# Attention products in 64x64 tiles, and the first token block of the second phase placed into the first, in a hybrid encoder layer on 8 cores

## The edit

Attention: the blocks are cut into halves of 64 keys, each with the 192 queries that its band can reach, and each product uses 64 rows and 64 columns of TensorE. Scores of the two halves go to PSUM partitions 0 to 63 and 64 to 127; a group's exp and table product cover 2x384 columns in place of 2x512. Values and sums become separate 64-column products, in two passes over a block: in each pass one key half makes values and the other makes sums, and both halves change places in the other. The sums then lie on the same partitions as the values, so that the logarithm and the last product take one instruction each in place of two.

Phases: the wait for all of phase one is gone. Buffers of phase two are placed one by one over those of phase one that are done earlier, loads of w_down follow the first gate products, and the load, squares, mixing, LN1 and transposes of block 0 are tokens in phase one's list, the mixing from step 3 of attention's last stretch on. LN1's gain and bias of block 0, and LN2's of the last block, are applied by VectorE. The first token tile and k weights are loaded in two halves, its k products all start with the first half, and tile 1 is interleaved with tile 0. Loads of x, w_in and w_gu take rows of 2 KB.

```diff
-NXT, NST, NPT, NV, NYST = 3, 6, 5, 4, 3
+NXT, NST, NPT, NV, NYST = 3, 6, 6, 4, 3
-RATE, HOLD = 1.45, 10
+RATE, HOLD = 1.5, 30
+LEAD, PER = 3, 3
...
+    def first_steps(self):
+        ps = [len(self.prods) + j for j in range(4)]
+        for half in range(2):
+            for j in range(4):
+                if half == 0:
+                    self.prods.append(("k",) + XSEQ[0] + (j, 0, j))
+                self.tl.append(("mm", ps[j], half))
...
+                if i == NSEQ - 3 and k == 0:
+                    self.tl.append(("p2", ("al", 0)))
...
+                if i == NSEQ - 1 and k == 6:
+                    self.tl.append(("p2", ("lnp1",)))
+                    self.tl.append(("p2", ("xl2", 0, 2)))
+                    self.tl.append(("p2", ("sq", 0)))
...
-        while self.attn_step():
+        sched = {}
+        for k, t in self.lead:
+            sched.setdefault(k, []).append(("p2", t))
+        k = 0
+        while self.attn_step() or k <= max(sched):
+            self.tl += sched.get(k, [])
...
+        self.lead.append((LEAD, ("done1",)))
+        self.lead.append((LEAD, ("ssq", 0)))
+        for tt in range(4):
+            k = LEAD + 1 + PER * tt
+            for half in range(2):
+                order.append((k + 2 * half, ("mix", 0, tt, half)))
+            order.append((k + 3, ("ap1", 0, tt)))
+            order.append((k + 5, ("cast", 0, tt)))
+            order.append((k + 6, ("tr", 0, tt)))
...
+def attn_pieces(i):
+    bi, bb = divmod(i, 4)
+    ui, blk, di, m = attn_block(bi)
+    if di == 0:
+        k0 = HALO + 512 * m - 64
+        if bb:
+            return [[(k0 + 128 * bb + 64 * half, bb, 0, 192, 128 * (bb - 1) + 64 * half)] for half in range(2)]
+        return [[(k0 + 512, 4, 0, 128, 384), (k0, 0, 128, 64, 0)], [(k0 + 64, 0, 64, 128, 0), (k0 + 576, 4, 0, 64, 448)]]
+    d = CFG[di]
+    k0, k1 = (HALO + 512 * m - 256 + bb, HALO + 512 * m + 256 + bb) if di == 1 else (4 * m + bb, 2048 + 4 * m + bb)
+    return [[(k1, 4 + bb, 0, 128, 0), (k0, bb, 128, 64, 0)], [(k0 + 64 * d, bb, 64, 128, 0), (k1 + 64 * d, 4 + bb, 0, 64, 64)]]
...
-                        for k0, d, ch, nch, o0, N, vj, c0, first, last in attn_tiles(2 * g + u):
+                        pieces = attn_pieces(2 * g + u)
+                        for k in range(len(pieces[0])):
                             for h2 in range(2):
                                 rows = slice(64 * h2, 64 * h2 + 64)
...
-                                mm = e.matmul(out, lhsT=Kp[lp][rows, sl(k0, 128, d)], rhs=rhs, start=True, stop=True, skip_group_check=True)
+                                for half in range(2):
+                                    key, vj, c, n, q = pieces[half][k]
+                                    out = band_cols(pp[sp][64 * half:64 * half + 64, h2, 192 * u:192 * u + 192], di, c, n)
+                                    rhs = query_cols(Qp[lp][rows, :], di, m, 2 * (g % 2) + u, q, n)
+                                    mm = e.matmul(out, lhsT=Kp[lp][rows, sl(key, 64, CFG[di])], rhs=rhs, start=True, stop=True, skip_group_check=True)
...
-                                mm = e.matmul(out, lhsT=Vt[vsl][:, vj, h2 * 64:h2 * 64 + 128], rhs=rhs, start=first, stop=last, skip_group_check=True)
+                    for bb in range(4):
+                        pt, u = PT[(2 * bi + bb // 2) % NPT], bb % 2
+                        pieces = attn_pieces(4 * bi + bb)
+                        for k in range(len(pieces[0])):
+                            for half in range(2):
+                                rows = slice(64 * half, 64 * half + 64)
+                                key, vj, c, n, q = pieces[half][k]
+                                sums = int(half != phase)
+                                for h2 in range(2):
+                                    vcol = 64 if sums else 128 * h2
+                                    out = sum_cols(pp[2][64 * h2:64 * h2 + 64, sums, :], di, bb, q, n)
+                                    rhs = band_cols(pt[rows, h2, 192 * u:192 * u + 192], di, c, n)
+                                    mm = e.matmul(out, lhsT=Vt[vsl][rows, vj, vcol:vcol + 64], rhs=rhs, ...)
...
-            stage1_done(w)
...
+                    if tb == 0:
+                        w.wait_ge(s_const["lnp1"], 16)
+                        e.scalar_tensor_tensor(out=x[:], in0=zb[:], scalar=mv[0][:, 0:1], in1=lnp1[:, 0, :], op0=ALU.subtract, op1=ALU.mult).then_inc(s_a1n, 1)
+                        w.wait_ge(s_a1n, k)
+                        e.scalar_tensor_tensor(out=x[:], in0=x[:], scalar=sc[0][:, 1:2], in1=lnp1[:, 1, :], op0=ALU.mult, op1=ALU.add).then_inc(s_a1, 1)
...
+            for half, s_w, s_x in ((0, s_w1a, s_x0a), (1, s_win[1], s_xt[0])):
+                ks_ = slice(4 * half, 4 * half + 4)
+                e.dma_start(out=win[:, 1, ks_, :], in_=w_in_d[1, ks_].rearrange("k p n -> p k n")).then_inc(s_w, 16)
+                e.dma_start(out=xT[0][:, ks_, :], in_=xt_d[XSEQ[0][1] - 2, ks_].rearrange("k p t -> p k t")).then_inc(s_x, 16)
```

More of the change, by code:

```diff
@@ L128, in tile_steps, with conv_steps @@
                 yield
-        if i < 8 or i >= 20:
-            self.tl.append(("hbg", i))
-            for j in range(4):
-                self.product("gc", c, n, j, i)
-                yield
[L134 to L138, removed]
+        if i < 8 or i >= 20 or c == 1 and 2 <= n < 2 + MIDCONV:
+            yield from self.conv_steps(i)
+    def conv_steps(self, i):
+        c, n = XSEQ[i]
+        self.tl.append(("hbg", i))
+        for j in range(4):
+            self.product("gc", c, n, j, i)
+            yield
+            self.product("u", c, n, j, i)
+            yield
+        for j in range(4):
+            self.product("gb", c, n, j, i)
+            yield
@@ new lines, in first_steps @@
+    def first_steps(self):
+        ps = [len(self.prods) + j for j in range(4)]
+        for half in range(2):
+            for j in range(4):
+                if half == 0:
+                    self.prods.append(("k",) + XSEQ[0] + (j, 0, j))
+                self.tl.append(("mm", ps[j], half))
+                if half == 1:
+                    self.tick()
+                    self.defer(1, "ev", ps[j])
+                    yield
+        self.nbank += 4
+        for kind, i in (("v", 0), ("k", 1), ("q", 0), ("v", 1), ("q", 1)):
+            for j in range(4):
+                self.product(kind, *XSEQ[i], j, i)
+                yield
+        for i in range(2):
+            yield from self.conv_steps(i)
@@ L206, in attn_step @@
             self.tl.append(("mul", g - 2))
[L207 to L210, removed]
+        if g >= 4:
+            self.tl.append(("pv", g // 2 - 2, g % 2))
+            if g % 2 and acc_step(g // 2 - 2) is not None:
                 self.accs.append(g // 2 - 2)
@@ L329, in tick, with take @@
             self.tl.append(it[1])
-    def take(self, *key):
-        self.pair[key] = len(self.uses)
-        self.uses.append(key)
+    def take(self, *key, pair=None):
+        if pair is None:
+            pair = self.npair % 4
+            self.npair += 1
+        self.pair[key], self.prev[key] = pair, self.holder.get(pair)
+        self.holder[pair] = key
     def mix(self, tb, tt):
-        self.take("mix", tb, tt, 0)
-        self.take("mix", tb, tt, 1)
-        self.tl.append(("mix", tb, tt))
+        for half in range(2):
+            self.take("mix", tb, tt, half)
+            self.tl.append(("mix", tb, tt, half))
     def mix_late(self, tb, tt):
@@ L368, in build @@
         tl = self.tl
[L369 to L374, removed]
[L375 to L383 removed]
+        self.early = [("al", 0), ("xl2", 0, 0), ("xl2", 0, 1), ("xl2", 0, 2), ("sq", 0)]
+        self.take("ssq", 0, pair=3)
+        self.lead.append((LEAD, ("done1",)))
+        self.lead.append((LEAD, ("ssq", 0)))
+        order = []
+        for tt in range(4):
+            k = LEAD + 1 + PER * tt
[4 more added lines that the diff above has]
+            order.append((k + 6, ("tr", 0, tt)))
+            if tt == 0:
+                order.append((k + 3, ("xl2", 0, 3)))
+        order.sort(key=lambda it: it[0])
+        for k, t in order:
+            if t[0] in ("mix", "tr"):
+                self.take(*t, pair=3)
+            self.lead.append((k, t))
         for tb in range(NB):
@@ L386, in build @@
             for f in range(NF):
+                if tb == 0 and f == 13:
+                    tl.append(("lnp2",))
+                if tb == 0 and 1 <= f <= NF // 2:
+                    tl.append(("wdl", f - 1))
                 if nxt:
@@ L420, in count @@
     def count(self):
-        tl = self.tl
-        self.mix_n = tally(t[1:] for t in tl if t[0] == "mix")
+        tl = self.early + [t for _, t in self.lead] + self.tl
+        self.mix_n = tally(t[1:3] for t in tl if t[0] == "mix" and t[3] == 1)
         self.ap1_n = tally(t[1:] for t in tl if t[0] == "ap1")
@@ L427, in count @@
         self.ap2_n = tally(t[1:] for t in tl if t[0] == "ap2")
```

(173 more changed lines are left out.)

629 lines of the change are left out of this document (302 added, 327 removed).

## What the kernel has to compute

```python
D_MODEL, ATTN_WIDTH, CONV_WIDTH, HEAD_DIM, D_FF = 1024, 512, 512, 64, 2816
ATTN_CONFIGS = ((128, 1), (512, 4), (2048, 16))       # (window, dilation)

def _layer(x, ...):
    q, k, v, u, gate_b, gate_c = split(x @ w_in)      # 6 x 512 columns, 8 heads of 64
    attn = _mixed_dilated_attention(q, k, v)          # each query sees keys at k*d, |k| <= 64,
                                                      # ALiBi bias, for d = 1, 4, 16; the three
                                                      # results weighted by softmax of their lse
    conv = gate_b * conv3_centred(gate_c * u)         # depthwise, width 3
    mix = concatenate([_rmsnorm(attn, g_attn), _rmsnorm(conv, g_conv)]) @ w_o
    x = _layernorm(ALPHA * x + mix, ln1_g, ln1_b)
    ffn = (silu(x @ w_gate) * (x @ w_up)) @ w_down
    return _layernorm(ALPHA * x + ffn, ln2_g, ln2_b)
```

## Where the time went without the edit

| what | value |
|---|---|
| median of 3 runs | 3410.2 us (3402.62 to 3875.95) |
| the profiled execution's own time | 3412.83 us |
| its span, on the slowest core | 3411.3 us (cores: 3369.6 to 3411.3) |
| mean granted TensorE clock | 0.976 to 0.983 over the cores |
| PE busy (TensorE products) | 3203.6 us, 94% |
| VectorE / GpSimd / ScalarE busy | 1535.8 / 1187.2 / 1023.7 us |

### One profiled run, no edit

One profiled execution on the slowest core, in us unless ns is written; L12 is line 12 of the kernel. 1 busy time (PEld: TensorE's weight loads), 2 busy tenths in 40 slices (PEclk: granted clock), 3 DMA queues, 4 the chain that ended last, 5 costly groups with the idle time before them and its releaser, 6 DMA issues.

```text
span 3411.3 us, 55201 instructions; the slowest of 8 cores (3369.6 to 3411.3 us)
## 1 busy us (share of the span) xinstructions
PE 3203.6 (94%) x19328; PEld 1538.6 (45%) x19328; DVE 1535.8 (45%) x2451; ACT 1023.7 (30%) x1322; POOL 1187.2 (35%) x868
## 2 busy tenths in 40 slices
PE   6997989999999839999999999999999999999997
PEld 2443554555545414444444444444444444444443
DVE  1322664655779833343343434434433434434332
ACT  1112766777767612111111111111111111111110
POOL 2442320000466532433424424434434244244232
PEclk9998999999999969999999999999999999999999
DMA  9667688877666364324334333253243343342431
GB/s 161 116 142 159 154 197 191 221 184 210 176 180 178 110 150 162 122 93 164 123 103 154 115 127 138 83 173 120 93 167 118 105 155 119 116 142 91 162 105 56
DMA packets 257211, 480.76 MB, mean 141 GB/s; under 512 B 102736, under 2 KB 178512, under 8 KB 249936
## 3 DMA queue, kind: packets, MB, share of 16 engines
q1 hardware_dynamic: 238928, 389.11, 36.0%
q0 software_dynamic: 18016, 88.12, 12.8%
HBM read 441.54 MB, written 101.71 MB: 159 GB/s over the span
## 4 chain that ended last, share of the span: by engine, by line
PE 80%; DMA 10%; DVE 3%; POOL 3%; issue 2%; ACT 1%; SPq 1%; DVEq 0%; POOLq 0%; ACTq 0%
PE ps L812 33%; PE ps L823 18%; PE ps L705 11%; PE ps L790 6%; PE ps L763 4%; DMA a_Vt<-vs 3%; PE ps L733 3%; PE ps L702 3%; DMA c_wr<-wgu 2%; DMA a_win<-w_in 1%; DMA a_win<-wgu 1%; DMA ks<-a_st 1%; DMA a_Kp<-ks 1%; PE ps L800 1%; DVE a_PT L1022 1%
## 5 line engine op out<-in xcount | busy, mean ns | idle before, releaser
L705 PE MATMUL ps<-a_xT,a_win 128*128 128x512 bf16 (+1 forms) x2816 | 651.2, 374 | 38.2 <-DMA a_xT<-xt 20.9
L812 PE MATMUL ps<-c_x1T,c_wr 128*128 128x512 bf16 x2816 | 628.3, 380 | 21.4 <-ACT c_x1T L905 10.1
L812 PE MATMUL ps<-c_x1T,a_win 128*128 128x512 bf16 x2816 | 631.1, 381 | 16.9 <-ACT c_x1T L905 10.2
L1097 DVE TENSOR_TENSOR c_hT<-ps,c_sg 128x512 bf16<-128x512 f32 x352 | 243.3, 691 | 881.7 <-PE ps L812 881.7
L913 ACT ACTIVATE c_sg<-ps 128x512 f32<-128x512 f32 x352 | 210.3, 597 | 1127.4 <-PE ps L812 1127.4
L860 ACT ACTIVATE a_PT<-ps 128x1024 bf16<-128x1024 f32 x384 | 392.6, 1025 | 219.0 <-PE ps L733 215.2
L812 PEld LDWEIGHTS ps<-c_x1T,c_wr 128*128 128x128 bf16 x2816 | 274.2, 98 | 353.9 <-issue 28.1
L812 PEld LDWEIGHTS ps<-c_x1T,a_win 128*128 128x128 bf16 x2816 | 275.0, 98 | 351.5 <-issue 26.7
L705 PEld LDWEIGHTS ps<-a_xT,a_win 128*128 128x128 bf16 x2816 | 252.2, 99 | 314.5 <-issue 68.6
L1022 DVE TENSOR_TENSOR a_PT<-a_PT,a_et 128x1024 bf16<-128x1024 bf16 x384 | 301.0, 790 | 163.5 <-ACT a_PT L860 160.1
L1190 POOL TENSOR_TENSOR c_sc<-c_sc,c_mhalf 128x1 f32<-128x1 f32 x128 | 78.9, 617 | 839.0 <-DVE c_sc L927 838.4
(11 more groups left out here) (81 smaller groups left out, 3049.0 us busy)
## 6 DMA issues: line engine op xcount, KB each, us to landing
a_win<-wgu SPq DMA_DIRECT2D x176, 512.0 KB, 3.5
c_wr<-wgu SPq DMA_DIRECT2D x176, 512.0 KB, 3.4
a_Vt<-vs SPq DMA_DIRECT2D x256, 192.0 KB, 4.2
c_x<-xo SPq DMA_DIRECT2D x64, 512.0 KB, 8.4
yo<-c_ob POOLq DMA_DIRECT2D x64, 512.0 KB, 3.2
a_xT<-xt POOLq DMA_DIRECT2D x28, 1024.0 KB, 11.4
a_Kp<-ks SPq DMA_DIRECT2D x16, 1024.0 KB, 9.8
vs<-a_vst SPq DMA_DIRECT2D x80, 192.0 KB, 5.8
```

What stands on the lines that cost most here:

```text
L705: mm = e.matmul(bank(b)[:, 0:nt], lhsT=win[:, cb, k, j * 128:(j + 1) * 128], rhs=xs[:, k, lo:lo + nt], start=k == 0, stop=k == 7, skip_gro ...
L812: mm = e.matmul(pp[u % 4][:, g, :], lhsT=wr[gi % 4][:, g, k, :], rhs=x1T[:, k, :], start=k == 0, stop=k == 7)
L1097: e.tensor_tensor(out=hT[:, f, :], in0=pp[u % 4][:, 1, :], in1=sg[f % 2][:], op=ALU.mult).then_inc(s_hT, 1)
```

## Forecast, written ahead of the run

The prediction took TensorE to bound interleaved projections and attention, followed by a largely idle seam between the phases. Attention, seam, and start and end gave 3410 - 40 - 50 - 8 = 3312 us, range 3240 to 3395 us.

## Measured

Run time went up by 2.4%.

The changed kernel took 3486.5 us (median of 4 runs) beside 3406.4 us for the kernel before: a ratio of 1.0235, 95% interval 1.0201 to 1.0269. It is slower by 2.35%, about 80 us, where 3312 us was forecast. In some runs of every kernel, one of the four here (3904 us), cores ran at a lower clock than in the rest; the two medians above count such runs, while the ratios and the times of the experiments leave them out.

A forecast was written before the change was run, and what follows sets the result against it.

The forecast's parts named there:

- TensorE limits the attention stretch: While projections and attention are interleaved, TensorE is the limit, busy 433.87 of 460 us.
- priced attention by columns and product count: Attention: a group falls from 0.775 us to 0.65 to 0.70, with 42 instructions for 14; 40 us gained over 384 groups.
- the gain by columns: Attention: with four tiles overlapping, 384 scores and 768 values column times a group, 0.50 us with nothing lost.
- The strongest way to the other side: Attention: short products do not overlap, about 25 ns each, 1.05 us a group, 105 us more, about 3457 us; slower 0.11.
- The 11% given to slower: Whole kernel: chance 0.11 that the change makes it slower by over 2%.
- The seam: Between the phases, 1200 to 1280 us: 45 of 52 idle us back, a few from the clock, 50 us.
- the sum's mis-sized term: The 50 us subtracted in the forecast sum for putting the first block's reload, squares and mixing into projections and attention.
- The start: First products need half a weight block and half a token tile; with two GpSimd passes dropped at the end, 8 us.

The follow-up runs named there:

- the nops: The kernel before, array work unchanged, with 56 empty instructions for each attention group on TensorE's queue, 21,504 in all; 4645 us.

## Review

### Why the prediction was wrong

The forecast was 3312 us, 98 us less than before; the kernel took 3486.5 us, 80 us more.

The prediction said that TensorE limits the attention stretch. That was right, and is why idle time of TensorE there went straight into the end.

It then priced attention by columns and product count: 0.775 us a group before, 0.65 to 0.70 after, a gain of 40 us. This step failed, in two parts.

On core 1, 13 of the 19 spells at the lower level began within 5 us of the start of a stall of 1.5 us or more. The kernel before with the 64x64 products and nothing else took 3499.5 us, about 3% more; the changed kernel with the products of before took 3389 us (a single run). With most loads of the values left out, stalls in the kernel with the 64x64 products alone fell from 75 to 43 us. Rewriting only the projections into 128-column pieces added nearly as many instructions over the whole phase, 58% as many in the attention stretch, and 9 us of stalls: their density counts for more than their number.

Second, the gain by columns. The quick groups at full clock, without an idle stretch (core 4; us from the first product to what follows), are these:

| dilation | scores before, after | values a group before, after |
|---|---|---|
| 1 | 0.325, 0.19 | 0.445, 0.44 |
| 4 | 0.347, 0.26 | 0.452, 0.46 |
| 16 | 0.397, 0.50 | 0.452, 0.46 |

The four tiles do overlap: products of one set start 3 to 4 ns apart. The Trainium skill, "TensorEngine Tiling (Array Packing)", section Key Properties, says that "Different tiles can execute LdWeights and Matmul in parallel", and the trace agrees. But a values pass streams 768 columns, 0.32 us at the pace of the 512-column products (216 ns each), and took 0.46, 14 ns a product and no less than a group of before. And scores at dilation 16 got slower. Their keys lie 32 bytes apart, and loading 64 of them took 192 to 215 ns, more than 128 of them before (138 to 163), where 64 adjacent ones took 103; each set of four waited for it, 8 loads before and 16 now. The three dilations weigh the same, so by these quick groups -0.14, -0.08 and +0.11 us a group over 128 groups each would be 14 us gained, not 40.

Even these 14 us did not come, as many groups are slower: without the idle stretches over 0.22 us and at full clock, scores of the changed kernel took 0.22, 0.37 and 0.54 us in the mean and values 0.45, 0.48 and 0.47 (core 1). Over all 384 groups that is 330 us, and 328 with the 64x64 products alone, against 311 before (0.81 a group; the 0.775 had been read at dilation 1): 18 to 20 us lost where 40 were to be gained. With most loads of the values left out in both, it was 315 against 310, so part of the loss goes with that traffic; what else slows the groups stays open.

The strongest way to the other side was put as tiles that do not overlap, 25 ns a product, 3457 us. The direction and roughly the size came, but by luck and not by that mechanism: the tiles overlapped, at 14 ns a product. The 11% given to slower covered only the array.

The seam: 50 us back was expected. It gave 28, and 12 of those were lost again behind it. The first block's mixing waits for the sums of squares, which TensorE made with three values passes of attention left (core 1: at 1253.8 us, attention ended at 1259.8), so its chain on VectorE still ran alone; 46 us of seam remained of 74. The loads of w_down moved from the idle seam to beside the first gate weights, where the DMA engines were full, and TensorE waited 13 us there on one core in place of 3. That was the sum's mis-sized term. The start gave 9 us and the end 5 where 8 were put for both together.

### What to carry to other kernels

Count the engine's instructions as a stream with a bandwidth of its own: products cut into small tiles are worth only what is left after the fetch. What hurts is to use instructions up densely, the more so on busy DMA engines (75 us of stalls, 43 with part of the traffic left out). Waits named "issue" that break a group in its middle are the sign; look for an instruction transfer 2 to 3 us before each restart. And when work is lifted out of an idle stretch, ask what else was using it.

### What the runs showed of the hardware

- TensorE's instructions come in transfers of 16,384 bytes, 256 instructions each; TensorE never got more than 443 instructions past 256 k before transfer k (from 0) began, and restarted 2 to 3 us after the start of a late one. Nops count as instructions there (247 transfers for 63,339 with the nops, as for 63,394 of the changed kernel).
- A weight load of 64 columns took 103 ns with adjacent bf16 keys, 132 to 156 ns at a stride of 4 and 192 to 215 ns at 16, against 98 ns for 128 adjacent columns of values; 128 keys took 93 ns adjacent, 110 at a stride of 4 and 145 at 16.
- A nop on TensorE's queue cost 58 ns of the kernel's time, and nops in a row started 71 ns apart.
- Leaving out 300 loads, in packets of 384 and 1,536 bytes, made the kernel before 0.7% faster with TensorE already 96% busy: the DMA share in the stage went from 0.80 to 0.55.
